# Sums of squares shared between VectorE and TensorE, one subtraction moved to VectorE, masks ahead of a product

## The chip, the cores and the metric

One Trainium2 chip, all 8 of its cores. Each core makes 128 of the 1024 frames of the output; no core talks to another. The metric is the device time in microseconds of the slowest core. The kernel before took 597.56 us in the median of 3 runs (597.41 to 598.51).

Engines: PE is TensorE, DVE is VectorE, ACT is ScalarE, POOL is GpSimd, SP is SyncE, which issues all loads. PEld is PE's weight load.

## The reference

One layer of a hybrid encoder, float32, 1024 frames of width 1024. Cut to what matters here:

```python
mod = silu(c) @ ada_w + ada_b                 # six vectors: sh1, sc1, g1, sh2, sc2, g2
h = rms_norm(x, norm_mix_g) * (1 + sc1) + sh1
proj = h @ w_in0                              # queries, keys, values | r, k, v and low-rank columns
# RWKV-7 heads: decay, a = sigmoid(...), kk = unit(k * k_k), k = k * (1 + (a - 1) * k_a)
#   state = state * w + (state @ -kk) (kk * a) + v k ;  y = state @ r
# other heads: attention in a window of 128 frames with sinks
x = x + g1 * (concat(rwkv_out, attn_out) @ w_out)
h = rms_norm(x, norm_ffn_g) * (1 + sc2) + sh2
x = x + g2 * conv_ffn(h)
```

`rms_norm` divides each frame by the root of the mean of its 1024 squares. The parts touched here are that first mean, the first projection and the product that makes the new k.

## The kernel before

A core holds the frames up to and with its own, turned, as 8 tiles X of 128 channels by 1024 frames (float32, 0.5 MB each, loaded in pairs by four transfers). Every engine has its own instruction stream, written out in order by hand; semaphores join the streams. An engine that waits holds all that is behind it in its stream.

**Start.** ACT squares the 8 tiles into a ring of three (`sqt`, line 344). PE sums the squares over the channels with a matrix of ones: per tile two halves of 512 frames, each float32 product shown as two instructions of 512 columns, so four per tile. Between tiles 1 and 2 it also makes `cond`, the copy of silu(c) in all partitions, from eight diagonal blocks that DVE wrote into `junk` (line 668). ACT then takes the logarithm and the exponential, which gives `rstd` (lines 355 to 357).

**Adaptive coefficients.** The 48 tiles of mod are made in two ways. The 8 of the first shift are products on PE with one column each (`shift_mm`, weights `adas`), the other 40 are multiply-and-accumulate instructions of DVE (`ada`, line 678, weights `adat`). `coefficients(t)` (line 687) makes the scale `modA` and adds the bias to the shift of tile t.

**First projection.** Tile t of X is multiplied by `rstd` (DVE, line 685), then ACT writes it twice with scale and shift: rounded to the type float32r (`HI`) and in full (`X`). DVE subtracts the two (`LO`, line 703). Weights are split in the same way into `whi` (ACT) and `wlo`; each product of 128 by 1024 is HI whi + LO whi + HI wlo. `wlo` of the first weights is made by DVE (line 672), of the other eight by POOL (`split_lo`, line 1092), in order of their numbers. PE interleaves, for t from 0: the shift product of tile t, and from t = 2 on a block of the first and a block of the second weights for tile t - 2 (the loop over `KT + AHEAD`). So `pre_block(0, 0)` comes behind two shift products and waits for the LO of tile 0; this is called T0 below.

**Recurrence.** The 8 heads and 1024 frames are cut into 8 units (4 pairs of heads, 2 halves of 512 frames). In unit `it` PE inverts 8 triangular blocks by five levels of doubling; DVE masks each level's product out of PSUM (`joint(lev, g)`, line 918, two halves g) and copies part of the other results (`xr_evac`, line 887). Meanwhile unit `it + 1` is made ready: on DVE a scan (`decay_sum`, line 749), then `k_scaled`: omka = 1 - k_a, km = a k_a + omka (line 757), km = k km (line 759), then later the unit vector kk and its product t (`kk_unit`, lines 763 and 765). POOL makes `Tr` and subtracts the identity from `Lm` (line 1165), and then in `scaled(it + 1)` four products of which the first (kb, line 1121) waits for km. DVE also carries the state of unit `it - 1` from chunk to chunk (`state`, line 880). The order in unit `it` on DVE before the change: decay_sum, k_scaled (with the product), attended or scores, joint(0, 0), joint(0, 1), xr_evac, then the levels. In unit 0 k_scaled stands between the two joints.

**End.** Output projection, second norm, and the ConvFFN over 22 tiles of weights of 1.5 MB each.

## Time and profile before

| | |
|---|---|
| median of 3 runs | 597.56 us |
| the profiled execution's own time | 597.76 us |
| its longest span (core 6) | 595.9 us |
| spans of cores 0 to 7 | 595.7, 587.7, 594.9, 587.3, 595.2, 587.9, 595.9, 595.0 us |
| mean granted clock of cores 0 to 7 | 0.980, 0.991, 0.980, 0.991, 0.980, 0.991, 0.980, 0.980 |
| PE busy | 558.2 us, 94% |
| DVE busy | 421.3 us, 71% |
| ACT busy | 325.5 us, 55% |
| POOL busy | 219.8 us, 37% |

The page and all rows are of core 6 unless a row's group says otherwise. The span runs from a core's first to its last instruction; the execution's time is 1.9 us above the longest span. The granted clock is TensorE's, as a share of 2.4 GHz. In a row of a timeline the first number is the start in us from the start of the span, the second the duration, and in brackets the idle time of the engine before the row and what ended it.

### The profile page before, as it was taken

To read this page: it belongs to the slowest core of one execution; us is meant where nothing else is said; L and a number is where in the kernel's file an instruction comes from. 1 tells how busy PE (TensorE), PEld (TensorE's weight loads), DVE (VectorE), ACT (ScalarE), POOL (GpSimd) and SP (SyncE) were. 2 spreads that over 40 slices of the span, in tenths; PEclk is the share of its full clock that TensorE was granted. 3 is DMA by queue.
4 is the path that set the end of the run, shared out by engine and by line. 5 is a ranking of instruction groups with operands and counts; after the bars stand their busy time and mean duration, and the time that the engine had idled before them with its cause. 6 is when DMAs were issued, how large, how long until landed. Compare 5 with 4: busy or idle time off the path is not lost.

```text
span 595.9 us, 10485 instructions; the slowest of 8 cores (587.3 to 595.9 us)
## 1 busy us (share of the span) xinstructions
PE 558.2 (94%) x3931; PEld 492.9 (83%) x3931; DVE 421.3 (71%) x838; ACT 325.5 (55%) x606; POOL 219.8 (37%) x165
## 2 busy tenths in 40 slices
PE   2959999999999999999999999999999889999996
PEld 1558888888898879888988989888988789999995
DVE  1176797898435878896889778885661346888886
ACT  3543535221345988689777978674732274444442
POOL 0010043312146375473737464564100035444442
PEclk9965999999999999999999999999999999999999
DMA  8986649976650002000200002000306099999920
GB/s 230 332 272 166 221 123 318 279 268 177 212 178 0 10 3 71 1 1 10 71 3 2 1 0 73 2 2 1 108 1 211 13 305 331 343 338 340 345 107 35
DMA packets 16545, 82.01 MB, mean 138 GB/s; under 512 B 1648, under 2 KB 2416, under 8 KB 13680
## 3 DMA queue, kind: packets, MB, share of 16 engines
q1 hardware_dynamic: 16496, 81.34, 42.3%
q8 instruction: 32, 0.52, 0.4%
q14 instruction: 17, 0.14, 0.1%
HBM read 80.81 MB, written 0.52 MB: 136 GB/s over the span
## 4 chain that ended last, share of the span: by engine, by line
PE 82%; DVE 9%; issue 4%; ACT 3%; DMA 1%; SPq 0%; DVEq 0%; POOL 0%; ACTq 0%
PE ps L1186 80%; DVE sh L880 2%; PE ps L1278 2%; DMA con<-consts 1%; DVE Pm L918 1%; DVE sh L871 1%; PE ps L1485 1%; DVE Xf L937 1%; DVE XR L887 0%; DVE modA L690 0%; DVE Lm L927 0%; DVE km L757 0%; DVE t L765 0%; DVE kk L763 0%; DVE Km L928 0%
## 5 line engine op out<-in xcount | busy, mean ns | idle before, releaser
L1180 POOL TENSOR_TENSOR dlo<-slot,dhi 128x1024 fp32r<-128x1024 f32 x22 | 52.2, 2372 | 113.8 <-ACT dhi L637 113.8
L1186 PEld LDWEIGHTS ps<-h,slot 128*128 128x128 f32 x704 | 82.0, 190 | 3.6 <-issue 1.7
L1186 PE MATMUL ps<-h,slot 128*128 128x130 f32 x704 | 82.5, 275 | 1.5 <-DVE h L1050 1.5
L487 ACT ACTIVATE XR<-ps 128x512 fp32r<-128x512 f32 x144 | 78.6, 594 | 9.4 <-PE ps L1186 7.9
L678 DVE SCALAR_TENSOR_TENSOR junk<-adat,cond 128x1024 f32<-128x1024 f32 x40 | 58.7, 1466 | 8.6 <-DMA adat<-adaw 6.4
L880 DVE SCALAR_TENSOR_TENSOR sh<-sh,pend,ps 64x64 f32<-64x64 f32 x128 | 35.7, 279 | 34.8 <-PE ps L1186 31.9
L1094 POOL TENSOR_TENSOR wlo<-wraw,whi 128x1024 fp32r<-128x1024 f32 x8 | 20.6, 2575 | 97.3 <-ACT whi L351 97.3
L1186 PE MATMUL ps<-XR,Pm 128*128 128x256 f32 (+1 forms) x320 | 54.3, 292 | 0.2 <-DVE XR L887 0.2
L1186 PE MATMUL ps<-HI,whi 128*128 128x512 f32 x144 | 47.0, 408 | 6.5 <-DVE LO L703 6.5
L1078 DVE TENSOR_TENSOR alo<-gu,ahi 128x128 fp32r<-128x128 f32 x22 | 45.7, 2075 | 0.8
L1186 PE MATMUL ps<-LO,whi 128*128 128x512 f32 x144 | 46.2, 403 | 0.0
L1186 PE MATMUL ps<-HI,wlo 128*128 128x512 f32 x144 | 46.1, 402 | 0.0
L1186 PE MATMUL ps<-Pm,XR 128*128 128x128 f32 x256 | 40.9, 282 | 3.9 <-DVE Pm L918 3.9
L1186 PEld LDWEIGHTS ps<-XR,Pm 128*128 128x128 f32 x320 | 43.0, 190 | 0.5 <-issue 0.3
L918 DVE TENSOR_TENSOR Pm<-ps,con 128x256 fp32r<-128x256 f32 x80 | 33.4, 422 | 14.1 <-PE ps L1186 13.0
L1153 POOL TENSOR_TENSOR Tr<-Lm,con 128x512 fp32r<-128x512 f32 x16 | 20.4, 1276 | 59.6 <-DVE Km L928 59.6
L642 ACT ACTIVATE gu<-ps,vec 128x128 f32<-128x128 f32 x44 | 17.8, 455 | 40.5 <-PE ps L1186 40.5
L477 ACT ACTIVATE vu<-ps 64x128 f32<-64x128 f32 x64 | 17.5, 273 | 38.9 <-PE ps L1186 37.9
L1186 PEld LDWEIGHTS ps<-Pm,XR 128*128 128x128 f32 x256 | 33.7, 191 | 5.3 <-DVE Pm L918 4.6
L1186 PEld LDWEIGHTS ps<-HI,whi 128*128 128x128 f32 x144 | 27.5, 196 | 11.7 <-issue 6.5
L887 DVE CAST XR<-ps 128x512 fp32r<-128x512 f32 x48 | 32.8, 684 | 0.7
L1186 PEld LDWEIGHTS ps<-LO,whi 128*128 128x128 f32 x144 | 28.2, 196 | 6.2
(243 smaller groups left out, 1316.9 us busy)
## 6 DMA issues: line engine op xcount, KB each, us to landing
slot<-wffn SPq DMA_DIRECT2D x22, 1536.0 KB, 26.4
adat<-adaw SPq DMA_DIRECT2D x40, 512.0 KB, 6.4
wring<-wown SPq DMA_DIRECT2D x5, 1024.0 KB, 7.0
wraw<-wpre SPq DMA_DIRECT2D x9, 512.0 KB, 8.2
X<-xF SPq DMA_DIRECT2D x4, 1024.0 KB, 12.6
adas<-adaw SPq DMA_DIRECT2D x8, 512.0 KB, 13.6
wo<-wout SPq DMA_DIRECT2D x4, 1024.0 KB, 5.9
con<-consts SPq DMA_DIRECT2D x1, 736.0 KB, 10.4
```

What stands on the lines that cost most here:

```text
L477: act.activation(vu[ip % 2][own, c, :], ps[own, 6, (c % 2) * P:(c % 2 + 1) * P], ACT.Copy).then_inc(sem("u"), 1)
L487: act.activation(XR[:, 4 * g + 2 * b:4 * g + 2 * b + 2, :, :].rearrange("p a b c -> p (a b c)"), ps[:, 2 * g + b, :], ACT.Copy).then_inc(s ...
L642: act.activation(gu[:, 2 * (f % 2) + p, :], ps[:, f % 4, p * TOK + HALO:(p + 1) * TOK], ACT.Identity, bias=vec[:, c + 3:c + 4], scale=vec[ ...
L678: dve.scalar_tensor_tensor(out=junk[:, :], in0=adat[:, n % 4, :], scalar=1.0, in1=cond[:, :], op0=ALU.mult, op1=ALU.mult, accum_out=mod[:, ...
L880: dve.scalar_tensor_tensor(out=sh[d, c + 1, d], in0=sh[d, c, d], scalar=pend[ip % 3][d, c:c + 1], in1=ps[d, 6, o + d.start:o + d.stop], op ...
L887: dve.tensor_copy(XR[:, 4 * g + 2:4 * g + 4, :, :].rearrange("p a b c -> p (a b c)"), ps[:, 2 * g + 1, :]).then_inc(sem("xr_b"), 1)
L918: dve.tensor_tensor(firsts(Pm[lev][:, G4[g], :], lev), firsts(quad(4 + g), lev), firsts(bc(cm(C_LEV + lev), 4), lev), ALU.mult).then_inc(s ...
L1078: dve.tensor_tensor(alo[:, f % 3, :], gu[:, 2 * (f % 2), :], ahi[:, f % 3, :].bitcast(F32), ALU.subtract).then_inc(sem("act_made"), 1)
L1094: pool.tensor_tensor(wlo[n % 3][:, :], wraw[n % 3][:, :], whi[n % 3][:, :].bitcast(F32), ALU.subtract).then_inc(sem("wlo_made"), 1)
L1153: pool.tensor_tensor(Tr[par][:, G4[g], :], Lm[:, G4[g], :], bc(cm(C_OFF1), 4), ALU.mult).then_inc(sem("t0"), 1)
L1180: pool.tensor_tensor(dlo[:, f % 4, :], slots[f % RING][:, 2 * D:], dhi[:, f % 4, :].bitcast(F32), ALU.subtract).then_inc(sem("dlo"), 1)
L1186: return pe.matmul(dst, lhsT, rhs, start=start, stop=stop, skip_group_check=True)
```

## The change

Four edits.

- `sqt` becomes four tiles. ACT writes the squares of tile 0 to slot 0 and of the others to slots 1 to 3 in turn. DVE adds the squares of tiles 1 to 4 into slot 0 (four additions of 128 by 1024, behind the blocks of `junk`), and PE sums slot 0 and then tiles 5, 6 and 7. `cond`'s products come ahead of all sums, and `ssq_mm` is signalled once.
- The low part of the second weights is made by DVE, behind the coefficients of tile 1, in place of POOL. POOL begins with the third.
- The load of the second weights is issued behind the first `adat` and the first `adas`.
- `k_scaled` is split: `k_product` holds its last instruction. In units 1 to 6 joint(0, 0) comes ahead of `k_scaled`, and joint(0, 1) and xr_evac ahead of `k_product`. In unit 0 the order stays.

```diff
--- before.py
+++ after.py
@@ -55,6 +55,7 @@
 DOTS = (6, 10, 14, 18, 22, 24, 28, 32, 32)
 RUN = 3
 AHEAD = 2
+SUMMED = 5
 SHIFT_W = TOK + 2
 G_TILE, K_TILE, V_TILE, Q_TILE, R_TILE = 0, 1, 2, 3, 7
 SQ = 4
@@ -142,7 +143,7 @@
         LO = at("LO", 68, [P, KT, S], F32R)
         X = at("X", 100, [P, KT, S])
         adat, cond, junk = row(132, 0, 156, ("adat", [P, 4, D]), ("cond", [P, D]), ("junk", [P, D]))
-        sqt, rstd, adas = row(156, 0, 192, ("sqt", [P, 3, S]), ("rstd", [P, S]), ("adas", [P, 4, D]))
+        sqt, rstd, adas = row(156, 0, 192, ("sqt", [P, 4, S]), ("rstd", [P, S]), ("adas", [P, 4, D]))
 
 
         pl, *pkv = row(156, 0, 192, ("pl", [P, S]), *[(f"pkv{n}", [P, S]) for n in range(2 * NJ)])
@@ -272,11 +273,12 @@
 
 
             load_pre(0)
-            load_pre(1)
             for t in range(KT):
                 load_ada(t)
                 need(sp, "ada_mm", t - 3)
                 sp.dma_start(adas[:, t % 4, :], adaw0[t]).then_inc(sem(f"adas_in{t % 4}"), 16)
+                if t == 0:
+                    load_pre(1)
             load_pre(2)
             sp.dma_start(con[:, 3 * P:], consts[:, 3 * P:]).then_inc(sem("con_in"), 16)
             sp.dma_start(lw[0][:, :, :], loraw[0]).then_inc(sem("lw_in0"), 16)
@@ -340,8 +342,8 @@
             act.preload_act_table_set(LOGS)
             for t in range(KT):
                 act.wait_ge(sem(f"x_in{t // 2}"), 16)
-                need(act, "ssq_mm", t - 2)
-                act.activation(sqt[:, t % 3, :], X[:, t, :], ACT.Square).then_inc(sem("sq"), 1)
+                need(act, "sq_sum", t - 3)
+                act.activation(sqt[:, (t - 1) % 3 + 1 if t else 0, :], X[:, t, :], ACT.Square).then_inc(sem("sq"), 1)
             act.wait_ge(sem("cond"), 3)
             act.activation(cond[:, :], two(0), ACT.Copy).then_inc(sem("cond"), 1)
 
@@ -352,7 +354,7 @@
 
 
             split_hi(0)
-            act.wait_ge(sem("ssq_mm"), KT)
+            act.wait_ge(sem("ssq_mm"), 1)
             log(rstd[:, :], two(4), bias=vec[:, V_EPS:V_EPS + 1], scale=1.0 / D)
             act.activation(rstd[:, :], rstd[:, :], ACT.Exp, scale=-0.5).then_inc(sem("rstd"), 1)
             split_hi(1)
@@ -668,8 +670,17 @@
                 last = dve.tensor_scalar(junk[:, k * P:(k + 1) * P], ident, ccol[:, k:k + 1], None, ALU.mult)
             last.then_inc(sem("cond"), 1)
 
-            dve.wait_ge(sem("whi_made"), 1)
-            dve.tensor_tensor(wlo[0][:, :], wraw[0][:, :], whi[0][:, :].bitcast(F32), ALU.subtract).then_inc(sem("wlo_made"), 1)
+            for t in range(1, SUMMED):
+                dve.wait_ge(sem("sq"), t + 1)
+                need(dve, "sq_sum", t - 1)
+                dve.tensor_tensor(sqt[:, 0, :], sqt[:, 0, :], sqt[:, (t - 1) % 3 + 1, :], ALU.add).then_inc(sem("sq_sum"), 1)
+
+            def first_lows(n):
+
+                dve.wait_ge(sem("whi_made"), n + 1)
+                dve.tensor_tensor(wlo[n][:, :], wraw[n][:, :], whi[n][:, :].bitcast(F32), ALU.subtract).then_inc(sem("wlo_made"), 1)
+
+            first_lows(0)
 
             def ada(n):
 
@@ -714,6 +725,8 @@
                 low_part(t)
                 if t + 1 < KT:
                     coefficients(t + 1)
+                if t == 0:
+                    first_lows(1)
 
 
             def jcol(j, a):
@@ -755,6 +768,9 @@
                 step(dve.tensor_scalar(omka[:, :], jcol(j, J_KA), -1.0, 1.0, ALU.mult, ALU.add))
                 done()
                 step(dve.tensor_scalar(h["km"], aa[it], jcol(j, J_KA), omka[:, 0:1], ALU.mult, ALU.add))
+
+            def k_product(it):
+                j, par = unit(it)
                 done()
                 dve.tensor_tensor(h["km"], pk[j][:, toks(par)], h["km"], ALU.mult).then_inc(sem("km"), 1)
 
@@ -820,6 +836,7 @@
 
 
             k_scaled(0)
+            k_product(0)
             squares_low(0)
             own_mix(G_TILE)
             kk_unit(0)
@@ -982,17 +999,19 @@
                     break
                 if nxt:
                     decay_sum(it + 1)
-                if it and nxt:
-                    k_scaled(it + 1)
                 if it == 1:
                     attended(2)
                 if it == 0:
                     scores(0)
                 joint(0, 0)
+                if nxt:
+                    k_scaled(it + 1)
                 if it == 0:
-                    k_scaled(1)
+                    k_product(1)
                 joint(0, 1)
                 xr_evac(it, 0, 1)
+                if it and nxt:
+                    k_product(it + 1)
                 for lev in range(NLEV):
                     if lev < NLEV - 1:
                         joint(lev + 1, 0)
@@ -1096,8 +1115,8 @@
             pool.wait_ge(sem("sums_in"), 16)
             pool.tensor_copy(blk_r[:, :], cm(C_BLK))
             pool.tensor_copy(ident_r[:, :], ident).then_inc(sem("pads"), 1)
-            pool.wait_ge(sem("wlo_made"), 1)
-            for n in range(1, NPRE):
+            pool.wait_ge(sem("wlo_made"), 2)
+            for n in range(2, NPRE):
                 split_lo(n)
 
             pool.wait_ge(sem("pre_mm"), NPRE - 1)
@@ -1188,16 +1207,19 @@
             pe.wait_ge(sem("sums_in"), 16)
             pe.wait_ge(sem("pads"), 1)
 
-            for t in range(KT):
-                pe.wait_ge(sem("sq"), t + 1)
+            pe.wait_ge(sem("cond"), 2)
+            for k in range(KT):
+                last = mm(ps[:, k // 4, k % 4 * P:(k % 4 + 1) * P], ones, junk[:, k * P:(k + 1) * P], start=(k % 4 == 0))
+            last.then_inc(sem("cond"), 1)
+            for t in range(SUMMED - 1, KT):
+                if t < SUMMED:
+                    pe.wait_ge(sem("sq_sum"), SUMMED - 1)
+                else:
+                    pe.wait_ge(sem("sq"), t + 1)
                 for hf in range(2):
-                    last = mm(ps[:, 4 + hf, :], ones, sqt[:, t % 3, hf * HALF:(hf + 1) * HALF], start=(t == 0), stop=(t == KT - 1))
-                last.then_inc(sem("ssq_mm"), 1)
-                if t == 1:
-                    pe.wait_ge(sem("cond"), 2)
-                    for k in range(KT):
-                        last = mm(ps[:, k // 4, k % 4 * P:(k % 4 + 1) * P], ones, junk[:, k * P:(k + 1) * P], start=(k % 4 == 0))
-                    last.then_inc(sem("cond"), 1)
+                    last = mm(ps[:, 4 + hf, :], ones, sqt[:, 0 if t < SUMMED else (t - 1) % 3 + 1, hf * HALF:(hf + 1) * HALF],
+                              start=(t < SUMMED), stop=(t == KT - 1))
+            last.then_inc(sem("ssq_mm"), 1)
 
 
             pe.wait_ge(sem("cond"), 1)
```

## Rows read from the trace of the kernel before

**Rows 1.** The page's busy times, core 6: us, share of the span, instructions.

```profile
PE 558.2 (94%) x3931; PEld 492.9 (83%) x3931; DVE 421.3 (71%) x838; ACT 325.5 (55%) x606; POOL 219.8 (37%) x165
```

**Rows 2.** Spans and mean granted clock of three cores.

```profile
core 1: 587.7 us, clock 0.991
...
core 6: 595.9 us, clock 0.980
...
core 7: 595.0 us, clock 0.980
```

**Rows 3.** PE's timeline, core 6: start, us, operation, count, idle before and its releaser.

```profile
11.08 6.16 PE L1186 MATMUL ps<-sqt,con 128*128 128x512 f32 x8 [11.08 <-POOL ident_r L1098]
...
18.87 10.46 PE L1186 MATMUL ps<-sqt,con 128*128 128x512 f32 x24
...
39.27 1.19 PE L1186 MATMUL ps<-HI,whi 128*128 128x512 f32 x2 [6.47 <-DVE LO L703]
```

**Rows 4.** PE's timeline of cores 3, 7 and 1, one row each, in this order.

```profile
10.38 5.13 PE L1186 MATMUL ps<-sqt,con 128*128 128x512 f32 x8 [10.38 <-POOL ident_r L1098]
...
38.45 1.19 PE L1186 MATMUL ps<-HI,whi 128*128 128x512 f32 x2 [6.43 <-DVE LO L703]
...
37.78 1.19 PE L1186 MATMUL ps<-HI,whi 128*128 128x512 f32 x2 [6.33 <-DVE LO L703]
```

**Rows 5.** Stretches (core 6, then core 1): PE, PEld, DVE, ACT, POOL, granted clock, DMA, GB/s.

```profile
39.00:56.00 17.00, 16.73 (x55) 14.59 (x56) 12.34 (x26) 7.13 (x6) 0.00 (x0) 0.50 0.63 189
...
41.50:60.00 18.50, 18.50 (x120) 16.60 (x120) 16.73 (x36) 9.66 (x9) 0.00 (x0) 1.00 0.89 290
```

**Rows 6.** Chain of waits, core 6, first 60 us: start, us, what.

```profile
29.37 1.12 ACT rstd L335
...
32.75 2.30 DVE modA L690
```

**Rows 7.** Timeline of DVE, ACT and POOL, core 6, 27 to 46 us.

```profile
27.23 1.23 DVE L672 TENSOR_TENSOR wlo<-wraw,whi 128x1024 fp32r<-128x1024 f32 x1 [15.00 <-ACT whi L351]
...
31.48 1.04 ACT L351 ACTIVATE whi<-wraw 128x1024 fp32r<-128x1024 f32 x1
...
32.67 2.36 POOL L1094 TENSOR_TENSOR wlo<-wraw,whi 128x1024 fp32r<-128x1024 f32 x1 [21.69 <-ACT whi L351]
...
43.26 0.21 DVE L690 SCALAR_TENSOR_TENSOR modA<-mod,sbias,vec 128x1 f32<-128x1 f32 x1
...
45.41 0.16 DVE L693 TENSOR_TENSOR mod<-ps,vec 128x1 f32<-128x1 f32 x1 [1.94 <-PE ps L1186]
```

**Rows 8.** ACT's timeline of core 4: squares of tiles 2 and 3, then 4.

```profile
13.29 2.23 ACT L344 ACTIVATE sqt<-X 128x1024 f32<-128x1024 f32 x2 [3.10 <-DMA X<-xF]
...
17.30 1.06 ACT L344 ACTIVATE sqt<-X 128x1024 f32<-128x1024 f32 x1 [1.78 <-DMA X<-xF]
```

**Rows 9.** Timeline of unit 2, core 6, around its first masks.

```profile
257.56 2.56 POOL L1165 TENSOR_TENSOR Lm<-Lm,con 128x1024 f32<-128x1024 f32 x1
...
257.91 2.75 DVE L759 TENSOR_TENSOR km<-pkv,km 128x512 f32<-128x512 f32 x1
...
261.17 0.66 PE L1186 MATMUL ps<-Pm,XR 128*128 128x128 f32 x4 [1.16 <-DVE Pm L918]
...
261.96 0.41 DVE L918 TENSOR_TENSOR Pm<-ps,con 128x256 fp32r<-128x256 f32 x1
...
262.62 0.59 DVE L880 SCALAR_TENSOR_TENSOR sh<-sh,pend,ps 64x64 f32<-64x64 f32 x2 [0.24 <-PE ps L1186]
...
265.55 1.23 POOL L1123 TENSOR_TENSOR ar<-kk,pb 128x512 f32<-128x512 f32 x1 [2.69 <-DVE t L765]
```

**Rows 10.** Lines 759, 757, 918: duration ns least, median, longest; first and last start.

```profile
L759 DVE TENSOR_TENSOR km<-pkv,km x8: 693/981/2754, 162.5 to 386.5; 128x512 f32<-128x512 f32 x8
...
L757 DVE TENSOR_SCALAR km<-aa,vec,omka x6: 605/934/1265, 224.1 to 385.8; 128x512 f32<-128x512 f32 x6
...
L918 DVE TENSOR_TENSOR Pm<-ps,con x80: 409/424/439, 193.7 to 431.2; 128x256 fp32r<-128x256 f32 x80
```

## The prediction

> **What bounds the kernel now.** I read the page's busy shares first [rows 1], then the cores' spans [rows 2], then the first 60 us as chain of waits and timeline [rows 3 to 8], because most of the diff is there, and last one unit of the recurrence [rows 9, 10].
>
> TensorE (PE) is busy 94% of the span [rows 1]. So removed work counts where PE works or waits. The time is that of the slowest core, and the cores fall in two groups: core 6 spans 595.9 us and core 7 595.0, core 1 only 587.7 [rows 2].
>
> The reader finds the cause in the first minute. I call T0 the start of the first product of the projection (HI with whi). It is 39.27 in core 6, 38.45 in core 7, 37.78 in core 1 [rows 3, 4]. Core 6 then runs at a granted clock of 0.50 (1.2 GHz) from 39 to 56 us, with PE busy 16.73 of 17.00 us; core 1 has 1.00 (2.4 GHz) in the whole of 41.5 to 60 [rows 5]. From T0 to the end of the span core 6 takes 595.9 - 39.27 = 556.6 us, core 7 also 595.0 - 38.45 = 556.6, core 1 587.7 - 37.78 = 549.9. Two things follow: a late rise of the clock costs a core 6.7 us, and among cores of one group a shift of T0 arrives at the end whole. Five cores belong to the late group (0, 2, 4, 6, 7), three to the early one, so the slowest core is a late one.
>
> What sets T0 is a single chain [rows 6]: PE's sums of squares, the logarithm from 29.37, exp, X times rstd on VectorE (DVE), the coefficient modA, HI and X on ScalarE (ACT), LO on DVE, PE at 39.27. In it stands one oddity: modA, one column, takes 2.30 us from 32.75, where the same line takes 0.21 later (43.26) [rows 6, 7]. GpSimd's (POOL's) low part of the second weights starts at 32.67 and takes 2.36 [rows 7]: DVE's little instruction ends with it.
>
> **Part 1: second weights' low part on DVE.** POOL no longer works beside modA, so 2.30 falls to 0.21: -2.09 us on the chain. What is late next on the chain is the other input of HI, and none of it comes near: ACT has whi ready by 31.48 + 1.04 = 32.5 [rows 7], before HI could start at about 33.1 (32.75 + 0.21 + 0.15), and PE has made its first shift products by 32.8, since it then idles 6.47 us until 39.27 [rows 3]. DVE pays for it behind the first LO with one subtraction of 1.23 us, the duration of the same operation for the first weights [rows 7]. PE needs this tile only behind its next shift group, whose end releases the coefficient at 45.41 [rows 7], so at about T0 + 6; DVE has it at T0 + 1.5. In a late core DVE idles 1.94 us before that coefficient, waiting for PE [rows 7]; the 1.23 us fit in. Without this cover (a core whose clock rises early has no such idle time) they cost up to 1.2 us, but not in the slowest core. Value: 0, ends 0 and +1.2. The weights' load, moved behind adat 0 and adas 0, lands later by those two transfers of 0.5 MB, 3.6 us at the 290 GB/s of core 1 in the first minute [rows 5]. Its user, ACT's second whi at 31.48, had no idle time for it (it follows exp directly) [rows 7], and there were 0.6 us between its end and HI. Value 0, as the load was issued at about 6 us; the other end, if it had landed only just in time, is 3.6 - 0.6 = +3.0. The two ada transfers land earlier and nobody waited for them: nothing.
>
> Here the Trainium skill explains the row (SBUF — State Buffer, "Who interferes with whom"): DVE and POOL share one pair of SBUF ports, as a lock held for the whole instruction, taken by DVE's instructions with two SBUF inputs or in a two-port mode; the 2.30 against 0.21 agrees. The same rule speaks against the last part of the change, see there.
>
> **Part 2: five tiles' squares summed on DVE.** Before, PE makes 4 products for each of 8 tiles; the timeline shows 8 of them (two tiles) in 6.16 us at the start and, behind cond's product, 24 in 10.46, that is 0.436 each [rows 3]. At 0.436 the first 8 would take 3.49, so 2.67 us are the price of the low clock after the first product (the granted clock reads 1.0 there, but the distance of the products is doubled). In core 3 the same 8 take 5.13, a price of 1.64 [rows 4].
> After, PE waits for the sum of tiles 0 to 4. The third X transfer lets tile 4's square start at 17.30 in core 4 [rows 8]; I take this for the slow cores. Square 1.06, add 1.23, two hand-overs of 0.05: PE starts at 19.7. The three adds before it run while ACT waits for X, 3.10 and 1.78 us [rows 8], and hide. Then four tiles, 16 products: 16 x 0.436 = 6.98. X lands 4.0 us apart (13.29, 17.30), so tiles 6 and 7 are squared by 22.4 and 23.3, and PE wants tile 7 not before 19.7 + 3 x 1.74 = 24.9. PE has idled about 4 us before, after the cond product, so I let it pay the low clock again: 2.67 as in core 6. Then the logarithm starts at 19.7 + 6.98 + 2.67 + 0.02 = 29.4, where it was at 29.37. So half of PE's summing is gone, and the squares' gain is given back to a late start and a cold clock. Ends: with core 3's price 28.3 (-1.0), with no low clock 26.7 (-2.7), with all 16 products low 26.7 + 6.98 = 33.7 (+4.3). I take -0.5, nearest to the two measured prices.
>
> **Part 3: first masks ahead of k's product.** Units 2, 4 and 6 of the eight show the same picture (km's longest durations start at 257.91, 322.36 and 386.46); unit 2 stands in the rows. POOL's Lm - ident runs 2.56 us from 257.56; DVE's product km from 257.91 takes 2.75 where 0.69 is its least; the first mask follows, and PE has stood 1.16 us for it [rows 9, 10]. Three times 1.16 = 3.5 us lie there at most.
> After the change the first mask can run at 257.5. It reads PSUM, and none of its 80 executions took over 0.44 us, whatever POOL did [rows 10]. But now omka and the tensor_scalar of km come behind it, while POOL works, and that line has taken from 0.61 to 1.27 us [rows 10]: it too is held up. So I let it wait for POOL's end, 257.56 + 2.56 - 0.2 (the part in which km's tensor_scalar disturbed it) = 259.9. Then with the durations of rows 9 and 10: omka 0.1, km 0.61, second mask at 260.65, XR 0.6, product 0.6, next mask at 262.2, where it stood at 261.96 [rows 9]. The state update behind it waited 0.24 us for PE until 262.62 [rows 9], and the 0.24 us of delay fit exactly. PE starts its first doubling 1.16 earlier and then waits for that state instead. Result 0 per unit; ends -1.16 (km not held up) and +0.3 (the mask's delay without its cover). In units 1, 3 and 5 the product ran before POOL's Lm - ident, and the first mask then stood waiting for PE, so nothing is gained there; behind it km may be held up by what is left of POOL's instruction, 0.3 us, again ahead of a mask that waited for PE: 0, end +0.3 each. Unit 0 keeps its order, unit 7 has no next k. POOL's kb, which waits for km, moves 1.6 us later; the POOL instruction behind it stood 2.69 us waiting for t [rows 9]: nothing.
> By the skill's rule (same page and section; a tensor_scalar can use both ports) km is held up as I assumed, and the part brings nothing; if only instructions with two SBUF inputs were held up, it would bring the 3.5 us, rival A.
>
> **Sum.** Own execution: -2.09 - 0.5 + 0 + 0 = -2.6; span 595.9 to 593.3, time 597.76 to 595.2. That execution lies 0.2 above the median of 597.56, so I say 595.0 for the median.
>
> **Rivals.**
> A. The units pay: km isn't held up, PE gains 1.16 three times, -3.5 more: 591.5. For: PE really waited. Against: km's tensor_scalar has been held up [rows 10]. 0.13.
> B. The clock is kinder: PE pays no low clock in the four sums (-2.2 more: 592.8), 0.08; or no core rises late after T0 (-6.7 more: 588.3), 0.03, as eight cores would have to agree where three did.
> C. The stall only changes its place: modA's 2.30 isn't POOL's doing, or DVE's extra 1.23 us land on PE's path, and of 2.6 us 1.3 to 2.6 come back: 596.3 to 597.6. Or the moved weights land too late (+3.0, the same result). For: DVE works 12.34 of 17 us there [rows 5]. Against: the 1.94 us of idle time [rows 7]. 0.10.
> D. Slower: PE, cold after its 4 us of idle time, stays at 1.2 GHz through all four tiles: +4.3 in place of -0.5, so 595.0 + 4.8 = 599.8. It decides against the change as soon as the logarithm starts later than 29.37 + 2.09 = 31.5, that is when over 4.8 us of the low clock's price (of 6.98) are paid. For: no row shows these sums from a standstill after a pause. Against: in cores 3 and 6 at most 2.67 us were paid from a standstill. 0.06.
> The forecast itself: 0.60, own range 593.8 to 596.2.
>
> **Chances.** A measurement here can tell about 0.2% (1.2 us), so faster is below 596.4. Forecast 0.60, A 0.13, B 0.11, less a little of the forecast's upper tail: 0.82. Same: C and that tail, 0.11. Slower: D and the unforeseen, 0.07. The range leaves out B's far case, part of D: 591.3 to 596.9.
>
> **What would show it.** Part 1: modA near 0.21 in the first tile, T0 7.8 us after the logarithm's start (9.9 before); wrong if it stays above 1 us. Part 2: PE's first sum near 19.7, logarithm within 28.3 to 29.6 in the slow cores. Part 3: km's tensor_scalar 2 us long in units 2, 4, 6, first mask near its unit's r product, PE's 1.16 gone at the first doubling but PE idle before the next blocks, units as long as before. And the slowest core still has its clock at 0.50 until some 15 to 18 us after T0; if that is gone, the time is below my range.

## The result, and the profile after

The changed kernel takes 593.7 us in the median of 10 runs, the kernel before 597.57 in 10 runs beside it. The ratio is 0.9934 with a 95% interval of 0.9922 to 0.9946: 3.9 us faster, where 2.6 was forecast (595.0). In some executions of any kernel here a die or both run some per cent longer at a lower clock; the medians in us count these, the ratios, here and below, leave them out. The profiled execution took 593.79 us. Its cores, then the page's busy times of core 0, the slowest:

```profile
core 0: 591.9 us, clock 0.979
core 1: 590.3 us, clock 0.979
...
core 7: 590.7 us, clock 0.979
```

```profile
PE 553.4 (93%) x3915; PEld 491.4 (83%) x3915; DVE 421.5 (71%) x843; ACT 324.3 (55%) x606; POOL 214.8 (36%) x164
```

The two groups of [rows 2] are gone here. All eight cores lie within 590.3 to 591.9, all at a mean clock of 0.975 to 0.982: every core is a late one. That belongs to the kernel and not to this one execution: of the 64 cores of the eight executions that the ratio counts, 58 have 0.983 or less and six have 0.990. The three early cores got 2.6 to 3.3 us slower and the five late ones 3.8 to 5.0 us faster, and only the latter counts.

The chain of waits of core 0 (start, us, what), and PE's timeline of its first 38 us:

```profile
29.34 1.12 ACT rstd L337
...
32.72 0.22 DVE modA L701
...
35.79 1.23 DVE LO L714
37.02 0.14 issue
37.16 22.84 PE ps L1205 x91
```

```profile
13.24 3.76 PE L1205 MATMUL ps<-junk,con 128*128 128x128 f32 x16 [13.24 <-DVE junk L670]
20.47 8.83 PE L1205 MATMUL ps<-sqt,con 128*128 128x512 f32 x16 [3.48 <-DVE sqt L676]
29.14 3.63 PE L1205 MATMUL ps<-ccol,adas 128*128 128x1 f32 x32
37.16 1.19 PE L1205 MATMUL ps<-HI,whi 128*128 128x512 f32 x2 [4.39 <-DVE LO L714]
```

Read them beside [rows 3, 6]. modA takes 0.22 where it took 2.30, and T0 follows the logarithm by 7.82 us (9.90 before). PE idles 3.48 us before the sums, and 16 products then take 8.83 where 16 x 0.436 = 6.98 would do. The granted clock is at half of full speed for a part of them:

```profile
21.00:24.00 3.00, 3.00 (x5) 1.21 (x4) 0.00 (x0) 3.00 (x4) 0.00 (x0) 0.50 1.01 332
```

The logarithm starts at 29.34, where core 6 had 29.37 before. In the other cores it starts at 27.85 to 29.56; the mean of the eight is 28.5 before and 28.7 after.

DVE's timeline of core 0 in the start:

```profile
35.79 1.22 DVE L714 TENSOR_TENSOR LO<-X,HI 128x1024 fp32r<-128x1024 f32 x1
36.93 0.21 DVE L701 SCALAR_TENSOR_TENSOR modA<-mod,sbias,vec 128x1 f32<-128x1 f32 x1
37.06 0.15 DVE L704 TENSOR_TENSOR mod<-ps,vec 128x1 f32<-128x1 f32 x1
37.13 1.22 DVE L681 TENSOR_TENSOR wlo<-wraw,whi 128x1024 fp32r<-128x1024 f32 x1
...
43.29 0.16 DVE L704 TENSOR_TENSOR mod<-ps,vec 128x1 f32<-128x1 f32 x1 [1.12 <-PE ps L1205]
```

The second weights' low part costs DVE 1.22 us at 37.13, and before the coefficient at 43.29 it still waits 1.12 us for PE: hidden, as said. Two stretches of core 0 (columns as in [rows 5]):

```profile
37.00:54.00 17.00, 16.84 (x56) 14.65 (x57) 13.27 (x27) 7.12 (x6) 0.00 (x0) 0.50 0.62 201
55.00:60.00 5.00, 5.00 (x34) 4.49 (x34) 3.27 (x7) 2.38 (x2) 0.00 (x0) 1.00 0.98 235
```

As in core 6 before, PE works for some 17 us behind T0 at 0.50 (1.2 GHz). The clock is at 2.4 GHz 17.7 us after T0; over the eight cores it is 15.1 to 17.8 us.

**Where the 4.0 us of span come from.** I compare core 6 before with core 0 after, whose clocks rise at nearly the same distance from T0 (17.8 and 17.7 us). T0 went from 39.27 to 37.16, -2.11, of which modA is 2.08 and the sums nothing (29.37 to 29.34). From T0 to the end the core took 556.6 us and now takes 554.7, so -1.9 comes from the units. The scan (`decay_sum`) is the first DVE work of a unit, so its starts mark the units' lengths, in us:

| unit | 0 | 1 | 2 | 3 | 4 | 5 | 6 |
|---|---|---|---|---|---|---|---|
| scan before, core 6 | 191.10 | 221.92 | 254.88 | 286.83 | 319.33 | 351.26 | 383.43 |
| scan after, core 0 | 188.94 | 219.75 | 252.70 | 284.01 | 316.51 | 347.81 | 379.98 |
| to the next, before | 30.82 | 32.96 | 31.95 | 32.50 | 31.93 | 32.17 | |
| to the next, after | 30.81 | 32.95 | 31.31 | 32.50 | 31.30 | 32.17 | |

Units 2 and 4 lost 0.64 and 0.63 us, the others nothing. Unit 6 has no scan behind it. From its scan to the last copy of the state (DVE, 445.38 before, 441.28 after) the kernel took 61.95 us and now takes 61.30: 0.65 less, which completes the 1.9.

The timeline of unit 2 after the change, DVE, POOL and PE of core 0, to be read beside [rows 9]:

```profile
255.38 2.38 POOL L1184 TENSOR_TENSOR Lm<-Lm,con 128x1024 f32<-128x1024 f32 x1
255.83 2.21 DVE L770 TENSOR_SCALAR km<-aa,vec,omka 128x512 f32<-128x512 f32 x1
257.59 0.64 PE L1205 MATMUL ps<-Pm,XR 128*128 128x128 f32 x4
257.96 0.41 DVE L935 TENSOR_TENSOR Pm<-ps,con 128x256 fp32r<-128x256 f32 x1
258.30 0.68 DVE L904 CAST XR<-ps 128x512 fp32r<-128x512 f32 x1
258.90 0.68 DVE L775 TENSOR_TENSOR km<-pkv,km 128x512 f32<-128x512 f32 x1
259.50 0.41 DVE L935 TENSOR_TENSOR Pm<-ps,con 128x256 fp32r<-128x256 f32 x1
...
262.75 1.22 POOL L1142 TENSOR_TENSOR ar<-kk,pb 128x512 f32<-128x512 f32 x1 [1.76 <-DVE t L781]
...
263.83 0.71 PE L1205 MATMUL ps<-nat,wd 128*128 128x128 f32 x4 [0.28 <-DVE sh L897]
```

km's tensor_scalar is held up, 2.21 us long, and POOL's instruction ends inside it, at 257.76. Add 2.18 us (254.88 - 252.70) to compare with [rows 9]. The mask of the next level starts at 261.68 on the clock of before, where it stood at 261.96; the state update behind it (259.83 here) has no wait for PE any more and starts at 262.01 in place of 262.62. PE's first doubling starts at 257.59 + 2.18 = 259.77 in place of 261.17, 1.40 earlier; its next products that wait for a state update start at 266.01, and before the change, with the same wait, they did so 0.61 later:

```profile
266.62 0.71 PE L1186 MATMUL ps<-nat,wd 128*128 128x128 f32 x4 [0.28 <-DVE sh L880]
```

### The profile page after: what moved, and what is told of

Same layout as the page of the kernel before. It is cut to its first block, busy times and chain, and to the rows that moved or that the text cites. A ratio compares the mean times of both kernels' runs of the same rounds, so it can differ in the third digit from the quotient of the medians.

```text
span 591.9 us, 10459 instructions; the slowest of 8 cores (590.3 to 591.9 us)
## 1 busy us (share of the span) xinstructions
PE 553.4 (93%) x3915; PEld 491.4 (83%) x3915; DVE 421.5 (71%) x843; ACT 324.3 (55%) x606; POOL 214.8 (36%) x164
## 4 chain that ended last, share of the span: by engine, by line
PE 83%; DVE 8%; ACT 3%; issue 3%; DMA 3%; SPq 0%; DVEq 0%; ACTq 0%
PE ps L1205 79%; DMA X<-xF 3%; PE ps L1300 2%; DVE sh L897 2%; DVE XR L904 1%; PE ps L1507 1%; DVE Pm L935 1%; DVE kk L779 1%; DVE t L781 1%; DVE y L1104 0%; PE ps L1363 0%; ACT pe L466 0%; ACT L596 0%; ACT HI L365 0%; DVE sqt L676 0%
## 5 line engine op out<-in xcount | busy, mean ns | idle before, releaser
L1113 POOL TENSOR_TENSOR wlo<-wraw,whi 128x1024 fp32r<-128x1024 f32 x7 | 18.0, 2567 | 96.8 <-ACT whi L353 96.8
L1097 DVE TENSOR_TENSOR alo<-gu,ahi 128x128 fp32r<-128x128 f32 x22 | 43.5, 1975 | 0.8
L644 ACT ACTIVATE gu<-ps,vec 128x128 f32<-128x128 f32 x44 | 17.8, 455 | 40.6 <-PE ps L1205 40.6
L479 ACT ACTIVATE vu<-ps 64x128 f32<-64x128 f32 x64 | 17.4, 272 | 39.6 <-PE ps L1205 38.1
L1205 PEld LDWEIGHTS ps<-HI,wlo 128*128 128x128 f32 x144 | 28.2, 196 | 6.2
```

Source lines behind the costliest of these rows:

```text
L479: act.activation(vu[ip % 2][own, c, :], ps[own, 6, (c % 2) * P:(c % 2 + 1) * P], ACT.Copy).then_inc(sem("u"), 1)
L644: act.activation(gu[:, 2 * (f % 2) + p, :], ps[:, f % 4, p * TOK + HALO:(p + 1) * TOK], ACT.Identity, bias=vec[:, c + 3:c + 4], scale=vec[ ...
L1097: dve.tensor_tensor(alo[:, f % 3, :], gu[:, 2 * (f % 2), :], ahi[:, f % 3, :].bitcast(F32), ALU.subtract).then_inc(sem("act_made"), 1)
L1113: pool.tensor_tensor(wlo[n % 3][:, :], wraw[n % 3][:, :], whi[n % 3][:, :].bitcast(F32), ALU.subtract).then_inc(sem("wlo_made"), 1)
L1205: return pe.matmul(dst, lhsT, rhs, start=start, stop=stop, skip_group_check=True)
```

## The experiments

Each ratio is to the kernel before on the same chip. Two lengths carry the readings: T0, and from T0 to the end of the span, beside the time at which the clock rose after T0.

**e1_low_only.** The kernel before, with only the low part moved to DVE:

```diff
-            dve.tensor_tensor(wlo[0]..., wraw[0]..., whi[0]..., ALU.subtract)
+            first_lows(0)
...
                     coefficients(t + 1)
+                if t == 0:
+                    first_lows(1)
-            for n in range(1, NPRE):
+            for n in range(2, NPRE):
```

> The kernel before with one part of the change: the second weights' low part on VectorE; the load order stays. My theory: modA's stall of 2.1 us goes and arrives at the end, so -2.1 us against before (ratio 0.9965); modA near 0.21 in the first tile, T0 7.8 us behind the logarithm's start. Rival (the stall only changes its place): modA is short but VectorE's extra 1.23 us delay PE, -0.9 or less. By the shared port pair of the Trainium skill (SBUF — State Buffer, Who interferes with whom) the stall goes whole.

Measured: ratio 0.9905 [0.989, 0.9921]. Timelines of DVE and PE of core 3, then a stretch of core 0:

```profile
31.25 0.21 DVE L694 SCALAR_TENSOR_TENSOR modA<-mod,sbias,vec 128x1 f32<-128x1 f32 x1
35.69 1.19 PE L1192 MATMUL ps<-HI,whi 128*128 128x512 f32 x2 [2.85 <-DVE LO L707]
```

```profile
41.50:59.50 18.00, 18.00 (x117) 16.17 (x117) 16.96 (x35) 9.51 (x8) 0.00 (x0) 1.00 0.93 282
```

modA takes 0.21, T0 comes 7.81 us behind the logarithm. The stall was POOL's doing. But the kernel gained 5.7 us (0.95%), not 2.1. In the profiled execution (without cores 6 and 7, whose mean clock was 0.941) the clock rose 3.3 to 3.4 us after T0 in cores 0 and 4, 9.0 in core 5 and 15.4 to 15.6 in cores 1 to 3: nobody reached the 17.7 of before. From T0 to the end they took 549.8 and 549.9, 552.5, and 555.4 to 555.6 us. The same shows without a trace: in the five executions that the ratio counts, 38 of 40 cores have a mean clock of 0.988 to 0.994 and two 0.982, where the kernel before has 0.980 to 0.982 or 0.991. So the rest of the gain is a kinder clock, and it belongs to this kernel; why the edit brings it is not shown. Cores 0 and 4, which rise as early as core 1 did before, need 549.8 and 549.9 us from T0 on, where core 1 needed 549.9: DVE's extra 1.22 us cost nothing there either, where the prediction had allowed up to 1.2.

**e2_units_only.** The kernel before, with only the units' order of the change:

```diff
-                if it and nxt:
-                    k_scaled(it + 1)
...
                 joint(0, 0)
+                if nxt:
+                    k_scaled(it + 1)
...
                 xr_evac(it, 0, 1)
+                if it and nxt:
+                    k_product(it + 1)
```

> The kernel before with only the split of k's scaling and product and the new order in units 1 to 6. My theory from the changed kernel's trace: each of units 2, 4, 6 is 0.6 us shorter, the others keep their length, -1.9 us against before (0.9968). Rival, my prediction: 0 (what PE wins at the first doubling it waits again for the state). Rival A: 3.5 us.

Measured: 0.9967 [0.9956, 0.9979], -2.0 us. From T0 to the end 554.5 to 554.8 us in cores 3, 4 and 6, whose clock rose 17.4 to 18.0 us after T0, 547.9 and 548.0 in cores 0, 2 and 5, where it rose after 3.1 to 3.5: 1.9 less than before in either group. Core 7 (17.6 us, 555.2) gained only 1.4, and core 1, whose clock rose after 14.8 us, took 553.4. The units' part alone gives what the profile of after gives to it.

**e3_sums_only.** The kernel before, with only the change's part on the squares:

```diff
-                need(act, "ssq_mm", t - 2)
+                need(act, "sq_sum", t - 3)
...
+            for t in range(1, SUMMED):
...
+                dve.tensor_tensor(sqt[:, 0, :], sqt[:, 0, :], sqt[:, (t - 1) % 3 + 1, :], ALU.add)
```

> The kernel before with only the sums' part: VectorE adds tiles 0 to 4, PE sums four, cond's products first. My theory: the logarithm starts where it did (28 to 29.5), since PE starts late and from a cold clock: 0 to -0.5 us. Rival: the sums bring 1 us or more; then the other two parts bring less than 4.0 together.

Measured: 0.9964 [0.9951, 0.9977], -2.2 us where 0 to -0.5 was expected: a miss, though the chain to T0 didn't get shorter, as expected. The logarithm starts at 27.16 to 29.79 and T0 stands at 37.05 to 39.70. But the clock rose 8.8 to 9.5 us after T0 in seven cores (552.4 to 553.2 from there to the end), 15.5 in core 0, which with T0 = 37.52 and 555.6 was the slowest (593.1). Two stretches of core 0, and from DVE's timeline of core 7 the stall, unchanged:

```profile
47.00:52.00 5.00, 5.00 (x19) 4.52 (x19) 3.33 (x6) 2.11 (x2) 0.00 (x0) 0.50 0.47 115
53.00:60.00 7.00, 7.00 (x48) 6.29 (x46) 4.89 (x10) 2.38 (x2) 0.00 (x0) 1.00 0.94 258
```

```profile
33.17 2.30 DVE L696 SCALAR_TENSOR_TENSOR modA<-mod,sbias,vec 128x1 f32<-128x1 f32 x1
```

From the three together it follows: the parts alone give 0.95, 0.33 and 0.36%, in sum 1.64%, the whole 0.66%. Two figures of each part do add up: 2.1 us at the stall, 1.9 in the units. What doesn't is the clock behind T0. It rises about 3, 9, 15 or 18 us after T0, and with the units of before the rest of the kernel, in the profiled executions, then takes 549.9, 552.5, 555.5 or 556.6 us: (556.6 - 549.9) / (17.8 - 3.3) = 0.46 us for each us at 1.2 GHz. The differences between the groups are as large as the parts themselves. The mean clocks of the other executions repeat each kernel's picture, so this is for the most part not chance of one execution.

**e4_scale_first.** The change, but omka and km's tensor_scalar ahead of the first mask again in units 1 to 6; the product stays behind XR:

```diff
+                if it and nxt:
+                    k_scaled(it + 1)
                 joint(0, 0)
-                if nxt:
-                    k_scaled(it + 1)
```

> The changed kernel, but in units 1 to 6 omka and km's scaling stand ahead of the first mask again (as before the change), and only the product stays behind XR. My theory: in units 2, 4, 6 the scaling (0.61 us) runs before GpSimd's long instruction and is not held up; second mask and XR are not delayed by it, and the product meets GpSimd at its end. PE's first doubling keeps its gain and the next mask comes some 0.6 us earlier: 0.3 to 0.6 us less per such unit, -1 to -1.8 us against the changed kernel, so about 0.991 of before. Rival: VectorE's whole work sets the unit's length, 0 against the changed kernel (0.9935).

Measured: 0.9892 [0.9876, 0.9907], 2.5 us below the changed kernel by the ratios, where 1 to 1.8 was expected. Of it 2.0 lie behind T0 (552.7 in place of 554.7 us in the cores whose clock rose 18 us after T0). The timeline of unit 2 in core 4:

```profile
254.56 0.60 DVE L770 TENSOR_SCALAR km<-aa,vec,omka 128x512 f32<-128x512 f32 x1
254.84 2.57 POOL L1185 TENSOR_TENSOR Lm<-Lm,con 128x1024 f32<-128x1024 f32 x1
255.19 0.44 DVE L935 TENSOR_TENSOR Pm<-ps,con 128x256 fp32r<-128x256 f32 x1
256.13 0.43 DVE L935 TENSOR_TENSOR Pm<-ps,con 128x256 fp32r<-128x256 f32 x1 [0.50 <-PE ps L1206]
256.66 0.69 DVE L904 CAST XR<-ps 128x512 fp32r<-128x512 f32 x1
257.27 0.69 DVE L775 TENSOR_TENSOR km<-pkv,km 128x512 f32<-128x512 f32 x1
257.88 0.41 DVE L935 TENSOR_TENSOR Pm<-ps,con 128x256 fp32r<-128x256 f32 x1
258.48 0.59 DVE L897 SCALAR_TENSOR_TENSOR sh<-sh,pend,ps 64x64 f32<-64x64 f32 x2 [0.18 <-PE ps L1206]
```

The tensor_scalar starts 0.28 us ahead of POOL's instruction and isn't held up; what runs beside POOL reads PSUM and isn't either; the product meets only POOL's last 0.14 us. DVE waits for PE again (0.50 and 0.18). From scan to scan (252.17 to 282.79) the unit takes 30.62 us, in place of 31.31 and of 31.95 before: -1.33 against before and -0.69 against the change (0.3 to 0.6 was expected).

Here the Trainium skill (SBUF — State Buffer, "Who interferes with whom") says that the order of issue decides who of DVE and GpSimd blocks: the one that comes first has the shared ports for its whole instruction. These rows agree: km first, 0.60 us; km second, 2.21.

**e8_all_behind.** The change, with omka and both instructions of km behind XR in units 1 to 6:

```diff
                 joint(0, 0)
-                if nxt:
-                    k_scaled(it + 1)
...
                 if it and nxt:
+                    k_scaled(it + 1)
                     k_product(it + 1)
```

> The changed kernel, but in units 1 to 6 both masks and XR stand ahead of all of k (omka, scaling, product). My theory: nothing of k is held up (GpSimd's long instruction is nearly over), the second mask comes when PE has it ready, and the next mask waits for scaling and product, 1.3 us behind XR: better than the changed kernel (0.9935) by 0 to 0.9 us, and worse than e4 by about 0.6 us for each of three units. Rival: the 1.3 us of k behind XR fall on the mask in all six units, and it is slower than the changed kernel.

Measured: 0.9909 [0.9892, 0.9926], 1.5 us below the changed kernel by the ratios (0 to 0.9 was expected). Units 2 and 4 take 30.98 us (core 2), 0.97 less than before, 0.33 less than in the changed kernel and 0.36 more than in e4 (0.6 was expected). Three orders of the same instructions stand at 31.31, 30.98 and 30.62: what stands beside POOL's 2.4 us decides, not how much work DVE has.

**e5_no_sums.** The change without its part on the squares; PE sums all eight tiles:

```diff
-                need(act, "sq_sum", t - 3)
+                need(act, "ssq_mm", t - 2)
...
-            for t in range(1, SUMMED):
...
-                dve.tensor_tensor(sqt[:, 0, :], sqt[:, 0, :], sqt[:, (t - 1) % 3 + 1, :], ALU.add)
```

> The changed kernel without the sums' part: PE sums all eight tiles as before; low part, load order and the units' order as changed. My theory: the parts' effects on T0 and on the units add up, what doesn't add is how long after T0 the clock rises; with the low part alone it rose 15.4 us or less after T0 instead of 17.8, so this kernel takes what the low part alone took less the units' 1.9: about 0.987 of before, faster than the whole change (0.9935). Rival: every part gives its gain by itself, the whole change is the best of them, and this one lies at or above 0.9935.

Measured: 0.9891 [0.9872, 0.991], faster than the whole change (0.9934). Timeline of core 1, DVE and PE:

```profile
31.55 0.21 DVE L695 SCALAR_TENSOR_TENSOR modA<-mod,sbias,vec 128x1 f32<-128x1 f32 x1
35.99 1.19 PE L1199 MATMUL ps<-HI,whi 128*128 128x512 f32 x2 [4.39 <-DVE LO L708]
```

The logarithm starts at 27.79 to 29.26 and T0 stands at 35.60 to 37.07, both as in the changed kernel (35.67 to 37.38). So the chain has no gain from the sums. And the clock rose 3.1 to 3.4 us after T0 in four cores and 8.9 to 9.5 in four, where with the sums it rose after 15.1 to 17.8. This profiled execution is the fastest of five (589.17 us). In the three from the median up (591.17 to 591.28) the slowest core has a mean clock of 0.981, so there a late core decides too; but of all 40 cores only six have such a clock, where in the changed kernel nearly all have. In this combination the sums' part costs 0.43%, 2.6 us, behind T0; alone (e3) it stood beside a gain of 2.2, in the same place. What decides between the groups of 3, 9, 15 and 18 us I couldn't find.

**e6_filled_wait.** e4, and while PE waits for the sums it makes four products of 128 by 256, shown as eight instructions:

```diff
+            for _ in range(4):
+                mm(ps[:, 2, 0:2 * P], ones, vec[:, 0:2 * P])
             for t in range(SUMMED - 1, KT):
```

> The kernel of e4 with four products more on PE (128 x 256, of the ones with the table of vectors, into a PSUM bank that nobody reads) between cond's products and the sums, where PE stands idle for 3.5 us. My theory: the sums pay for a cold clock because PE stood idle ahead of them; with work there the clock is at 2.4 GHz when they begin, 16 products take 7.0 us instead of 8.7 to 10.0, the logarithm starts 1.8 to 3 us earlier (26 to 27 us), and T0 with it; the time falls by 1.5 to 3 us against e4, unless the rise after T0 comes later. Rival (not the idle time but the start of the chip's clock itself): the sums keep 8.7 us and more.

Measured: 0.9853 [0.9838, 0.9869]. PE's timeline of core 0, then one stretch of it behind the sums:

```profile
12.46 3.60 PE L1206 MATMUL ps<-junk,con 128*128 128x128 f32 x16 [12.46 <-DVE junk L670]
15.90 1.89 PE L1206 MATMUL ps<-vec,con 128*128 128x256 f32 x8
19.59 7.13 PE L1206 MATMUL ps<-sqt,con 128*128 128x512 f32 x16 [1.80 <-DVE sqt L676]
```

```profile
29.50:49.50 20.00, 18.48 (x67) 16.69 (x68) 16.48 (x33) 9.90 (x9) 0.00 (x0) 0.50 0.77 254
```

The same 16 products take 7.13 us in all eight cores, where they took 8.72 to 10.06 in the changed kernel and 8.83 to 9.77 in e4. The logarithm starts at 25.27 to 26.76 and T0 stands at 33.09 to 34.58; in e4 it was at 35.51 to 36.67, so 2.4 and 2.1 us come of the filling at the two ends, and the ratios differ by 2.3 us (1.5 to 3 was expected). Against e5, where PE sums all eight tiles, T0 is 2.5 us earlier at either end. The price that the prediction had let PE pay (2.67) came from the pause (1.6 to 2.9 us of it in the eight cores of the changed kernel), and with the pause filled the sums' part does what it can. The clock fell all the same, between 27.9 and 30.9, where PE has only products of one column and waits, and rose 15 to 18 us after T0 in six cores and 3.5 us after it in two.

**e7_filled_gap.** e6, and behind the first shift product three more such products, behind the second eight:

```diff
                     shift_mm(t)
+                    if t < AHEAD:
+                        for _ in range(3 + 5 * t):
+                            mm(ps[:, 2, 0:2 * P], ones, vec[:, 0:2 * P])
```

> The kernel of e6 with eleven such products more behind the first two shift products (3 and 8), in the 4.4 us in which PE waits for the first LO. My theory: the clock falls because PE does only one-column products and then nothing; with work there it stays at 2.4 GHz through T0, end minus T0 falls from 551.1-552.7 to below 548 in every core, and the slowest core takes 3 to 6 us less than in e6. Rival 1: the clock falls all the same, and the products themselves, at the low clock, delay T0 by up to 4 us: slower. Rival 2: it stays up but VectorE's 4.2 us for each tile is the bound then, and under 2 us come of it.

Measured: 0.9766 [0.9748, 0.9785], 14.0 us below the kernel before, about 10 below the change and 5.2 below e6 (3 to 6 was expected). A stretch of core 7, then PE's timeline of core 3, the slowest:

```profile
17.00:70.00 53.00, 51.59 (x278) 42.42 (x279) 41.44 (x72) 31.04 (x29) 5.13 (x2) 1.00 0.82 270
```

```profile
30.68 1.95 PE L1206 MATMUL ps<-ccol,adas 128*128 128x1 f32 x16 [1.85 <-DMA adas<-adaw]
32.49 5.39 PE L1206 MATMUL ps<-vec,con 128*128 128x256 f32 x16
37.52 0.82 PE L1206 MATMUL ps<-HI,whi 128*128 128x512 f32 x2
```

Core 7 has 1.00 (2.4 GHz) in the whole of 17 to 70 us. From T0 to the end every core takes 544.4 to 544.5 us, where e4 took 552.7 in its slowest: 8.3 us for a rise 18 us after T0. T0 stands at 33.52 to 34.85 in five cores, at 35.69 in core 1 (its sums took 8.82), and at 35.83 and 37.52 in cores 2 and 3. Core 3 shows why: PE waited 1.85 us for adas, the clock fell, and the eight unread products took 5.39 us (3.70 in core 7) and held T0 up. They held it up in cores 4 and 5 too, where the clock stayed at 1.00 but adas also came late: T0 follows the logarithm by 8.9 and 9.3 us there, by 7.9 in core 7. A filler is itself work on the path as soon as something makes it slow or late.

**e9_fill_moved and e11_fill_moved.** e7 with eight products behind the first shift product and three behind the second; the second is a repeat on another chip.

```diff
-                        for _ in range(3 + 5 * t):
+                        for _ in range(8 - 5 * t):
```

> The kernel of e7 with its eleven unread products dealt out the other way: eight behind the first shift product, three behind the second. In e7 PE stood up to 1.85 us waiting for the second shift's weights, and where the clock fell by that (cores 2 and 3) the eight products behind ran low and pushed T0 from 34-35 to 35.8 and 37.5. My theory: now the products fill the wait for that load, the clock stays up in all cores, T0 is the logarithm's start plus 7.8 to 8.3 in all of them, end minus T0 stays 544.4, and the slowest core takes 1 to 2.5 us less than in e7: about 0.974 of before. Rival: the load lands earlier than the eight products end in most cores, the second shift and T0 move later, and nothing is won.

> The same kernel as e9, on a chip whose clock is not held at 0.81 (in e9's run end minus T0 was 562 us for that reason, where T0 itself came early, 32.8 to 34.1). My theory: end minus T0 is 544.4 in every core, the slowest core's span 544.4 + 34.1 = 578.5, its own time about 580.5, 0.972 of before. Rival: 0.9766 as e7.

Measured: 0.9765 [0.9729, 0.9802] and 0.976 [0.9711, 0.9809]. In both profiled executions the clock of all eight cores stood at about 0.81 for long parts of the span (the kernel before took 619.13 and 613.78 there), so the absolute times compare with nothing above. One stretch late in the span, core 3 of e11:

```profile
470.00:590.00 120.00, 119.72 (x776) 113.73 (x775) 84.18 (x150) 43.15 (x84) 49.63 (x21) 0.81 0.69 234
```

and the same stretch in core 0 of the changed kernel, on another chip:

```profile
470.00:590.00 120.00, 115.09 (x876) 107.99 (x874) 93.36 (x178) 52.99 (x109) 52.24 (x22) 1.00 0.80 266
```

In the first 60 us the clock was at 1.00, and there the point at issue could be read: T0 stands at 32.81 to 34.12 and 32.73 to 34.57 in all cores, none of them held up, and no clock fell before T0 or in the stretch behind it. T0 follows the logarithm by 7.93 us in every core, so the move does what it should at T0. The ratios expected of the two runs (0.974 and 0.972) supposed a full clock, and from T0 to the end the cores took 561 to 568 us and not 544.4. So whether the move beats e7 on a chip at full clock stays open: the two ratios are the same as e7's, but a part of each kernel ran at 0.81.

The Trainium skill (TensorE: Matmul & The Clock Gate, Part 1, "Seeing it yourself") describes a peak-current limiter that takes a die to 13/16 of its clock. 13/16 is 0.8125, and the first row agrees with that. The page has dense products on three cores of a die bring it on; here such work alone did not, as all eight cores of the chip of the second row had a granted clock of 0.99 or 1.00 in the same stretch.

**e10_no_low and e12_no_low.** The change without the low part and the load's move, beside e9 and e11.

```diff
-            first_lows(0)
+            dve.tensor_tensor(wlo[0]..., wraw[0]..., whi[0]..., ALU.subtract)
...
-            for n in range(2, NPRE):
+            for n in range(1, NPRE):
```

> The changed kernel without its part on the second weights (their low part on GpSimd, their load in the old place); sums and units' order as changed. My theory: modA is held up again, T0 comes 9.9 instead of 7.8 us behind the logarithm. If the clock rose as late after T0 as in the whole change, it would take 2.1 us more than that (0.997 of before); but the sums alone had their clock rise 9 us after T0 in most cores, so between that and 2.5 us less (0.993 to 0.997). Rival: the parts simply add up, exactly +2.1 us.

> The same kernel as e10, on a chip whose clock is not held at 0.81. My theory: slowest T0 38.6, the clock rises 9 or 15 us behind it, end minus T0 550.6 to 553.6: span 589.5 to 592, ratio 0.990 to 0.994, hardly slower than the whole change although modA's stall is back. Rival: the parts add up, 0.997.

Measured: 0.9918 [0.9891, 0.9944] and 0.9956 [0.9926, 0.9986]. DVE's timeline of core 0 of e10:

```profile
32.02 2.30 DVE L696 SCALAR_TENSOR_TENSOR modA<-mod,sbias,vec 128x1 f32<-128x1 f32 x1
```

The stall is back to the hundredth, and T0 follows the logarithm by 9.90 us in both. The first ratio lies just below what was expected of it (0.993 to 0.997), the second above (0.990 to 0.994, for a chip at full clock), and the clock rose anywhere from 3 to 15 us after T0. For the size of the low part's gain inside the whole they are inconclusive; for its place they aren't.

## Why the prediction was right, and where it missed

**Part 1, the stall: right in mechanism and size.** modA 0.22 (said 0.21), T0 7.82 us behind the logarithm (said 7.8), -2.08 against -2.09. e1 shows the cause alone, e3 and e10 show the stall where POOL keeps the work. DVE's extra 1.22 us were hidden with 1.12 us left over, and the moved weights made nobody wait (in core 0 ACT's second whi starts at 31.45, right behind exp).

**Part 2, the sums: right in mechanism, its small gain didn't come.** PE's first sum starts at 18.76 to 20.47 (said 19.7). The logarithm starts at 29.34 in the slowest core, inside the 28.3 to 29.6 that I gave for the slow cores; but all eight are slow ones now, and four of them start at 27.85 to 28.08, below it. In the slowest core the term measured 0.0 where I took -0.5: the low clock cost 8.83 - 6.98 = 1.85, less than the 2.67 I let it pay, but the start came 0.8 later than said. e6 settles the mechanism: with the pause filled the products take 7.13 us. e5 adds what I had not priced at all: with the sums on DVE the clock behind T0 rose later than without, in the changed kernel; in e3 it rose earlier than before the change.

**Part 3, the units: the step that failed.** I gave them 0, and they gave -0.64 each, 1.9 us, about half of the whole gain. The picture was right: km's tensor_scalar is held up and 2.21 us long, PE's 1.16 is gone. The wrong term is the end of km: I let omka (0.1) and then a whole 0.61 us run from POOL's end, but omka ran before the hold-up and the tensor_scalar ended only 0.28 behind POOL (258.04 against 257.76). That is 0.43 of the 0.52 by which the mask of the next level comes earlier than I said, at 261.68 and not at 262.2. And I kept the state's wait of 0.24 for PE as a floor; it went, because PE started its doubling earlier. So the state update came 0.61 us earlier, and the stretch is 0.64 shorter. I had also said that PE would idle before the next blocks and the units stay as long as before. The first holds in part: of the 1.40 by which the first doubling comes earlier, 0.61 is left where PE next waits for a state update. The second doesn't: the state's own wait for PE was gone, so its updates came earlier too. PE's waits for masks in the whole kernel fell from 3.9 to 0.4 us, and its waits for the state stayed at 4.5. Rival A (no hold-up, -1.16 each) isn't what happened in the change: its condition failed, though e4 shows that the 1.16 us per unit it named, and 0.17 more, lie there when the tensor_scalar goes ahead of POOL.

**The clock.** I said that the slowest core would still be at 0.50 until 15 to 18 us after T0, and it was (17.7). Rival B's far case (no late rise, a further -6.7) did happen in some cores of e1, e2, e5 and e6, and in all of them only in e7, e9 and e11, where PE was kept at work. Rival C is refuted by e1 and the 1.12 us of idle time. Rival D needed a logarithm later than 31.5; the latest was 29.56.

**Why the total was near.** Forecast -2.6 = -2.09 - 0.5 + 0 in the span, measured -4.0 = -2.11 + 0.0 - 1.9. The total came near for the stall's sake; the two other terms missed in opposite directions, by +0.5 and -1.9, and that they partly cancel is luck. The median of 593.7 lies inside the whole range of 591.3 to 596.9, but 0.1 below the forecast's own range of 593.8 to 596.2.

## What to carry to other kernels

Compare versions by stages with a fixed mark (here T0, and T0 to the end) and put beside each the time at which the clock rises, since total times of single parts don't add up when each of them also moves the rise of the clock. Ask of every pause of PE what it does to the speed behind it, and try unread products in it; keep the last of them short, as they delay the path when they turn slow. On DVE, place what POOL's long instruction has been seen to hold up (here instructions with their inputs in SBUF) ahead of it, and what reads PSUM beside it.

## What the runs showed of the hardware that I had not expected

- A DVE instruction held up by POOL doesn't take its whole duration behind POOL's end. Only 0.28 us are left for a tensor_scalar of 512 columns (0.60 alone, e4), 0.54 for a product of 512 (257.91 + 2.75 against 257.56 + 2.56; 0.69 alone) and 0.02 for one of one column [rows 7, 9].
- Four small products whose results nobody reads brought T0 forward by 2.1 to 2.4 us (e6 against e4), and eleven more took 8.3 us off the way from T0 to the end (e7 against e4), some of which the later T0 of cores 1 to 5 gave back.
- In the changed kernel and in e6 the clock fell in all eight cores while PE made its shift products, of one column each, or waited behind them.
- The two chips of e9 to e12 held the granted clock at 0.81 for long stretches, worth 16 to 22 us on the kernel before.
